# The gating branch's v computed by halves of its features, with all of gelu(v) kept until u's stage

**Profile.** How to read it: one execution, slowest core, us unless ns; L and a number is a source line. 1 busy time by engine, 2 the same in 40 slices (tenths; PEclk the granted TensorE clock), 3 DMA queues, 4 the chain that set the end, 5 groups by cost and what they waited for, 6 DMA issues and landing times.

```text
span 3362.9 us, 57114 instructions; the slowest of 8 cores (3339.1 to 3362.9 us)
## 1 busy us (share of the span) xinstructions
PE 3157.1 (94%) x18462; PEld 1573.8 (47%) x18462; DVE 2062.3 (61%) x3886; ACT 1629.9 (48%) x3986; POOL 1459.2 (43%) x1658
## 2 busy tenths in 40 slices
PE   5789998899999999999999999999999999999787
PEld 2334544445454544445444545444444445444555
DVE  4736657376584748476675657484846566574555
ACT  4414446164453627364554546373635364654462
POOL 3434425346352535445362525353543535252423
PEclk9999999999999999999999999999999999999888
DMA  8898768976787667766564545455455444465876
GB/s 158 205 192 169 162 140 168 184 178 173 164 223 191 183 174 181 176 194 207 179 191 168 152 157 151 157 190 168 163 188 170 145 166 153 150 190 201 263 250 201
DMA packets 173455, 603.24 MB, mean 179 GB/s; under 512 B 92144, under 2 KB 102768, under 8 KB 108016
## 3 DMA queue, kind: packets, MB, share of 16 engines
q1 hardware_dynamic: 154160, 459.07, 41.0%
q0 software_dynamic: 19008, 140.52, 24.6%
HBM read 637.28 MB, written 78.64 MB: 213 GB/s over the span
## 4 chain that ended last, share of the span: by engine, by line
PE 55%; DVE 13%; ACT 9%; DMA 8%; POOL 7%; issue 7%; SPq 1%; POOLq 0%; DVEq 0%; ACTq 0%
PE pb L387 44%; PE pb L394 8%; DMA sb_wb<-wall 6%; POOL sb_xa L1017 2%; DVE sb_st L919 2%; ACT sb_h L624 1%; DVE sb_S L902 1%; POOL sb_kd L1073 1%; DVE sb_x L811 1%; DVE sb_vtok L926 1%; DMA sb_wb<-wsc 1%; DVE sb_fr L842 1%; ACT sb_ktl L677 1%; ACT sb_fr L670 1%; POOL sb_fr L1092 1%
## 5 line engine op out<-in xcount | busy, mean ns | idle before, releaser
L387 PE MATMUL pb<-sb_h,sb_wb 128*128 128x512 bf16 (+1 forms) x6912 | 1516.0, 371 | 83.2 <-DMA sb_wb<-wall 36.3
L387 PEld LDWEIGHTS pb<-sb_h,sb_wb 128*128 128x128 bf16 x6912 | 669.9, 99 | 807.2 <-issue 138.1
L394 PE MATMUL pb<-sb_wb,sb_h 128*128 128x512 bf16 x3264 | 768.7, 386 | 44.4 <-DMA sb_wb<-wall 29.5
L976 DVE SCALAR_TENSOR_TENSOR sb_fr<-sb_fr,pb 128x512 f32<-128x512 f32 (+1 forms) x288 | 189.6, 658 | 631.7 <-PE pb L387 631.7
L394 PEld LDWEIGHTS pb<-sb_wb,sb_h 128*128 128x128 bf16 x3264 | 316.3, 99 | 412.1 <-issue 74.0
L750 ACT ACTIVATE sb_fr<-pb 128x512 f32<-128x512 f32 (+1 forms) x288 | 164.5, 574 | 698.1 <-PE pb L387 562.5
L1092 POOL TENSOR_TENSOR sb_fr<-sb_fr 128x512 f32<-128x512 f32 (+1 forms) x144 | 174.6, 1212 | 534.7 <-DVE sb_fr L845 534.7
L387 PE MATMUL pb<-sb_gu,sb_wb 128*128 128x512 bf16 (+1 forms) x1152 | 260.7, 370 | 4.0 <-DVE sb_gu L967 4.0
L387 PE MATMUL pb<-sb_kdT,sb_wb 128*128 128x512 bf16 (+1 forms) x1152 | 259.5, 368 | 0.0
L1146 POOL TENSOR_TENSOR sb_fr<-sb_fr,sb_gu 128x512 f32<-128x512 f32 (+1 forms) x144 | 160.8, 1117 | 194.3 <-ACT sb_fr L731 194.2
L387 PE MATMUL pb<-sb_vtok,sb_wb 128*128 128x512 bf16 (+1 forms) x1152 | 240.8, 367 | 2.0 <-DVE sb_vtok L978 0.6
(11 more groups left out here) (147 smaller groups left out, 4543.0 us busy)
## 6 DMA issues: line engine op xcount, KB each, us to landing
sb_wb<-wsc SPq DMA_DIRECT2D x314, 1024.0 KB, 6.1
sb_wb<-wall POOLq DMA_DIRECT2D x126, 1024.0 KB, 12.8
wsc<-sb_wb SPq DMA_DIRECT2D x48, 1024.0 KB, 8.2
yp<-sb_x SPq DMA_DIRECT2D x8, 2048.0 KB, 7.5
sb_x<-xp SPq DMA_DIRECT2D x7, 2048.0 KB, 13.0
sb_Bsp<-bspd SPq DMA_DIRECT2D x17, 512.0 KB, 7.9
sb_x<-xp POOLq DMA_DIRECT2D x1, 2048.0 KB, 12.6
sb_x<-spw POOLq DMA_DIRECT2D x1, 2048.0 KB, 21.6
```

The lines of the kernel that those rows point to most:

```text
L387: ins = e.matmul(p_[:, :T], lhsT=w_[:, kc, j * 128:(j + 1) * 128], rhs=src[:, kc, :T], start=kc == 0, stop=kc == 7)
L394: ins = e.matmul(p_[:, :], lhsT=h_[:, kc, tb * 128:(tb + 1) * 128], rhs=w_[:, kc, :], start=kc == 0, stop=kc == 7)
L976: e.scalar_tensor_tensor(out=gate[k % 4][:, :T], in0=gate[k % 4][:, :T], scalar=1.0, in1=pbank[where[("pm", u, k)]][:, :T], op0=ALU.add, o ...
```

**Timings so far.**

| what | value |
|---|---|
| time, median of 3 runs | 3363.87 us |
| the profiled execution's own time | 3364.41 us |
| its span (slowest core) | 3362.9 us |
| spans of the 8 cores | 3339.1 to 3362.9 us |
| TensorE matmuls busy | 3157.1 us, 94% |
| VectorE busy | 2062.3 us, 61% |
| ScalarE busy | 1629.9 us, 48% |
| GpSimd busy | 1459.2 us, 43% |
| chain that ended last: TensorE, VectorE, ScalarE, DMA, GpSimd | 55%, 13%, 9%, 8%, 7% |

**Task.**

```python
h = rms_norm(x, norm_g) * (1 + scale) + shift
u, v, z_a, q, f, i, z_b, g_a, g_b = split(h @ w_in)
u = gelu(u)
v = layer_norm(gelu(v), ln_v_g, ln_v_b)          # over all 1024 features of a token
y_a = gmlp_spatial(u, v, w_s, b_s) * silu(z_a)   # u * (tril(W_s) v + b_s), chunks of 128 tokens
o, s_new = hgrn2_recurrence(silu(q), k(f), i, log_f(f), s0)
y_b = rms_norm_per_head(o) * silu(z_b)
m = sigmoid(g_a) * (y_a @ w_pa) + sigmoid(g_b) * (y_b @ w_pb)
x = x + gate * (m @ w_o)
return x, s_new, v                               # v is an output for the sample streams
```

**Patch.** The groups of v run by halves of the features: all blocks with the first weight block, then all with the second. The first weight block is given back after `NB` groups, and GpSimd asks for the next block then. The whole of gelu(v) is held: for a prompt unit in all eight frames' buffers, for a sample unit in the tile of h that the next unit will use. The normalisation of block tb is done in the odd steps of u's stage (d = 9, 11, 13, 15 for a prompt unit) in place of v's. The discarded output of the squares of o goes into a part of `gu` that u has yet to fill. For the sample units the affine of v on GpSimd comes after the dense stage, and the stores of v and of the states are issued after all of the unit's weight loads; ScalarE waits for the store of v before it goes on to the next unit's h.

```diff
-        gvt = [fr[:, 2:4, :].rearrange("p a b -> p (a b)"), fr[:, 4:6, :].rearrange("p a b -> p (a b)")]
+        gvs = [[hT[i][:, 4 * k:4 * k + 4, :].rearrange("p a b -> p (a b)").bitcast(F32) for k in range(2)] for i in range(2)]
+        junk = [gu[:, 4 + 2 * k:6 + 2 * k, :].rearrange("p a b -> p (a b)").bitcast(F32) for k in range(2)]
...
+        def v_half(u, tb, half):
+            return fr[:, 4 * half + tb, :] if shape_of(UNITS[u][0])["p"] else gvs[(u + 1) % 2][tb][:, half * 512:(half + 1) * 512]
+
+        def v_both(u, tb):
+            return strided(fr[:, tb, :], 0, [(4 * 512, 2), (1, 512)]) if shape_of(UNITS[u][0])["p"] else gvs[(u + 1) % 2][tb].rearrange("p (a b) -> p a b", a=2)
...
@@ pe_prog
-                        if k == 0:
-                            (wa, va), (wc, vc) = weights(), weights()
-                        tok_group(("v", u, k), va if k % 2 == 0 else vc, k // 2, t_gv, t_gv.at(u, k + 1))
-                        if k == 2 * NB - 1:
-                            done(wa)
-                            done(wc)
-                            ada_block(B_V + 1)
+                        if k % NB == 0:
+                            w, w_ = weights()
+                        tok_group(("v", u, k), w_, k % NB, t_gv, t_gv.at(u, k + 1))
+                        if k % NB == NB - 1:
+                            done(w)
+                            ada_block(B_V + k // NB)
@@ act_prog
-                        tb, half = k // 2, k % 2
-                        if tb >= 2:
-                            e.wait_ge(t_vn.sem, t_vn.at(u, tb - 1))
-                        elif not q["p"] and l == 1:
-                            e.wait_ge(d_vo, 32)
-                        e.activation(out=gvt[tb % 2][:, half * 512:(half + 1) * 512], ..., func=AF.Gelu_apprx_tanh)
+                        half, tb = k // NB, k % NB
+                        e.activation(out=v_half(u, tb, half), ..., func=AF.Gelu_apprx_tanh)
...
+                        elif q["p"]:
+                            e.wait_ge(t_vn.sem, t_vn.at(u, k + 1))
                         e.activation(out=E(k % 2)[:, :T], in_=pbank[where[("za", u, k)]][:, :T], func=AF.Silu)
...
-                            e.activation(out=C(n % 2)[:, j * 128:(j + 1) * 128], ..., func=AF.Square, accum_out=ss[:, n, j:j + 1])
+                            e.activation(out=junk[n % 2][:, j * 128:(j + 1) * 128], ..., func=AF.Square, accum_out=ss[:, n, j:j + 1])
...
                     if not split:
+                        e.wait_ge(d_vo, 32)
                         squares(("norm", u + 1), t, u)
@@ dve_prog
-                        tb, half = (d - 1) // 2, (d - 1) % 2
-                        e.bn_stats(st6[:, tb, half], gvt[tb % 2][:, half * 512:(half + 1) * 512])
+                        half, tb = (d - 1) // NB, (d - 1) % NB
+                        e.bn_stats(st6[:, tb, half], v_half(u, tb, half))
...
-                    if d >= 3 and d % 2 == 1 and (d - 3) // 2 < NB:
-                        tb = (d - 3) // 2
+                    if d > 2 * NB and d % 2 == 1 and (d - 2 * NB) // 2 < NB:
+                        tb = (d - 2 * NB) // 2
                         e.wait_ge(t_lv.sem, t_lv.at(u, 2 * tb + 2))
+                        v2, vt = v_both(u, tb), vtok[:, tb, :].rearrange("p (a b) -> p a b", a=2)
                         if q["p"]:
-                            e.tensor_scalar(out=vtok[:, tb, :], in0=gvt[tb % 2], ...)
+                            e.tensor_scalar(out=vt, in0=v2, ...)
...
+                    if not q["p"] and dc == 4:
+                        e.wait_ge(t_vo.sem, t_vo.at(u, 4))
@@ pool_prog
+                    if kind == "v" and k == NB:
+                        casts(u, B_V)
...
-                    if d >= 2 and d % 2 == 0 and (d - 2) // 2 < NB:
-                        tb = (d - 2) // 2
+                    if 0 <= d - NB - 2 < NB:
+                        tb = d - NB - 2
...
+                if not q["p"]:
+                    gv = gvs[(u + 1) % 2]
+                    e.wait_ge(d_bc, 32 * (l + 1))
+                    for tb in range(NB):
+                        e.tensor_tensor(out=gv[tb], in0=gv[tb], in1=bcg, op=ALU.mult)
+                        e.tensor_tensor(out=gv[tb], in0=gv[tb], in1=bcb, op=ALU.add)
@@ sp_prog
-                    if not q["p"] and i == 14:
-                        for tb in range(2):
-                            e.wait_ge(t_vo.sem, t_vo.at(u, 2 * tb + 2))
-                            e.dma_start(out=v_out[l, tb * 128:(tb + 1) * 128, :], in_=gvt[tb])
-                    if not q["p"] and i == 18:
-                        e.wait_ge(t_S.sem, t_S.at(u, 32))
-                        e.dma_start(out=ss_out[l, 0], in_=S[:, l])
...
                     load(2 if i in ADA.get(u, {}) else 1)
+                if not q["p"]:
+                    for tb in range(2):
+                        e.wait_ge(t_vo.sem, t_vo.at(u, 2 * tb + 2))
+                        e.dma_start(out=v_out[l, tb * 128:(tb + 1) * 128, :], in_=gvs[(u + 1) % 2][tb])
+                    e.wait_ge(t_S.sem, t_S.at(u, 32))
+                    e.dma_start(out=ss_out[l, 0], in_=S[:, l])
...
```

More of the change, by code:

```diff
@@ L719, in act_prog @@
                     elif kind == "v":
-                        tb, half = k // 2, k % 2
-                        if tb >= 2:
-                            e.wait_ge(t_vn.sem, t_vn.at(u, tb - 1))
-                        elif not q["p"] and l == 1:
-                            e.wait_ge(d_vo, 32)
-                        e.activation(out=gvt[tb % 2][:, half * 512:(half + 1) * 512], in_=pbank[where[("v", u, k)]][:, :], func=AF.Gelu_apprx_tanh)._wait_ge(full, nfull[("v", u, k)]).then_inc(t_gv.sem, 1)
+                        half, tb = k // NB, k % NB
+                        e.activation(out=v_half(u, tb, half), in_=pbank[where[("v", u, k)]][:, :], func=AF.Gelu_apprx_tanh)._wait_ge(full, nfull[("v", u, k)]).then_inc(t_gv.sem, 1)
                     elif kind == "u":
+                        if k in (4, 6):
+                            e.wait_ge(t_sq.sem, t_sq.at(u, 4 * (NS - 1 + (k - 4) // 2)))
                         e.activation(out=gu[:, k, :T], in_=pbank[where[("u", u, k)]][:, :T], func=AF.Gelu_apprx_tanh)._wait_ge(full, nfull[("u", u, k)]).then_inc(t_gu.sem, 1)
@@ L740, in act_prog @@
                                 e.wait_ge(t_sq.sem, t_sq.at(u, 4 * (n - 2) + j + 1))
-                            e.activation(out=C(n % 2)[:, j * 128:(j + 1) * 128], in_=pbank[where[("o", u, n)]][:, j * 128:(j + 1) * 128], func=AF.Square, accum_out=ss[:, n, j:j + 1]).then_inc(t_sq.sem, 1)
+                            e.activation(out=junk[n % 2][:, j * 128:(j + 1) * 128], in_=pbank[where[("o", u, n)]][:, j * 128:(j + 1) * 128], func=AF.Square, accum_out=ss[:, n, j:j + 1]).then_inc(t_sq.sem, 1)
                 split = u + 1 < NU and UNITS[u + 1][0] != t
@@ L917, in dve_prog @@
                     if 1 <= d <= 2 * NB:
-                        tb, half = (d - 1) // 2, (d - 1) % 2
-                        e.bn_stats(st6[:, tb, half], gvt[tb % 2][:, half * 512:(half + 1) * 512])._wait_ge(t_gv.sem, t_gv.at(u, d)).then_inc(t_bn.sem, 1)
+                        half, tb = (d - 1) // NB, (d - 1) % NB
+                        e.bn_stats(st6[:, tb, half], v_half(u, tb, half))._wait_ge(t_gv.sem, t_gv.at(u, d)).then_inc(t_bn.sem, 1)
                         if half:
-                            e.bn_aggr(mv[:, tb, :], st6[:, tb].rearrange("p k o j -> p (k o) j"))._wait_ge(t_bn.sem, t_bn.at(u, 3 * tb + 2)).then_inc(t_bn.sem, 1)
@@ L922, in dve_prog @@
-                    if d >= 3 and d % 2 == 1 and (d - 3) // 2 < NB:
-                        tb = (d - 3) // 2
+                            e.bn_aggr(mv[:, tb, :], st6[:, tb].rearrange("p k o j -> p (k o) j"))._wait_ge(t_bn.sem, t_bn.at(u, NB + 2 * tb + 1)).then_inc(t_bn.sem, 1)
+                    if d > 2 * NB and d % 2 == 1 and (d - 2 * NB) // 2 < NB:
+                        tb = (d - 2 * NB) // 2
                         e.wait_ge(t_lv.sem, t_lv.at(u, 2 * tb + 2))
+                        v2, vt = v_both(u, tb), vtok[:, tb, :].rearrange("p (a b) -> p a b", a=2)
@@ L925, in dve_prog @@
                         if q["p"]:
-                            e.tensor_scalar(out=vtok[:, tb, :], in0=gvt[tb % 2], scalar1=mv[:, tb, 0:1], scalar2=rsv[:, tb:tb + 1], op0=ALU.subtract, op1=ALU.mult).then_inc(t_vn.sem, 1)
+                            e.tensor_scalar(out=vt, in0=v2, scalar1=mv[:, tb, 0:1], scalar2=rsv[:, tb:tb + 1], op0=ALU.subtract, op1=ALU.mult).then_inc(t_vn.sem, 1)
                         else:
-                            e.tensor_scalar(out=gvt[tb % 2], in0=gvt[tb % 2], scalar1=mv[:, tb, 0:1], scalar2=rsv[:, tb:tb + 1], op0=ALU.subtract, op1=ALU.mult).then_inc(t_vn.sem, 1)
@@ L929, in dve_prog @@
-                            e.tensor_copy(out=vtok[:, tb, :], in_=gvt[tb % 2])._wait_ge(t_vn.sem, t_vn.at(u, 2 * tb + 1)).then_inc(t_vn.sem, 1)
```

(31 more changed lines are left out.)

**After the run.** Faster: a run takes 1.4% less time than it did.

The changed kernel takes 3331.0 us (median of 5 runs, kernel before beside it 3368.01 us). In some executions the cores of one die run at a lower granted clock and the kernel takes some per cent longer; the ratios are of executions without that, and so are the traces. The ratio is 0.9861, 95% interval 0.9834 to 0.9888: 1.4% faster, which is 38 to 56 us of 3368.

The account below looks back on a forecast made before the run. TensorE, busy for 3157.1 of 3362.9 us, sets the end, so only its waits and the clock after them can change. Head gate 11, weights 9 and clock 2 us: 3364 - 11 - 9 - 2 = 3342 us, range 3312 to 3370 us.

Parts of the forecast that it names:

- VectorE's relief: v's stage: normalisations move to u's stage and ScalarE's buffer wait goes; 11 us of the 22.1 us head-gate wait given back.
- the weights: Weight blocks cast in flight: second v block needed four groups later, first freed four earlier; 9 of 65.8 us gained.
- the sample units: Two sample units: affine and stores move behind the gates; their 3 MB may delay the last unit's first weights; priced at nothing.
- the clock: TensorE's clock after waits: 2 us estimated for fewer cases of two groups taking 5.30 us where others take 3.62 us.
- the ground: Units with weights cast in flight: transfers mostly limited by the DMA engines, so only 9 of the 65.8 us taken.
- two reasons: v's stage: four normalisations of 0.81 us a unit leave, and ScalarE's 30.5 us wait for a v buffer is removed.
- The way to the other side: u's stage and last unit: 0.8 us bank wait in each of 18 units, stores 10 us; 3388 us, slower by over 2% 0.03.
- two groups behind a wait in zb: One place behind a wait: two groups (16 matmuls) took 5.30 us, others 3.62 us; 2 us estimated for fewer.

**Why the prediction was right, and where its sizes were wrong.**

The prediction was 22 us of gain, to 3342 us with a range of 3312 to 3370; the kernel stands at 3331.0 us and gained 47 us by the ratio, 37 by the two medians. The direction was right and so were the places where it acts. The price of VectorE's relief came out about right; those of the weights, of the sample units and of the clock were too small.

**The main cause is the order of v by halves of its features, through the weights: about 21 us of the 47.** With both blocks of v awaited before its first group and held to its last, and the rest of the change kept, the kernel was at 0.9922 of the kernel before instead of 0.9861, which is 20.5 us (8 to 33 by the intervals), and all of it in the first units, where weights are cast in flight. The prediction took 9 us of the 65.8 us that PE waited for such weights, on the ground that the transfers of those units are mostly limited by the DMA engines. This step failed. PE's waits for weight blocks, cast or read back, fell from 78.0 to 56.8 us on the mean of the cores. The engines were not always full. Core 1, 100 to 200 us: before, after the change, and with both blocks held (length, then busy us of PE, PEld, DVE, ACT, POOL, then granted clock, DMA share, GB/s):

```profile
100.00:200.00 100.00, 70.80 (x549) 37.80 (x547) 60.25 (x154) 37.12 (x125) 35.45 (x48) 0.88 0.90 193
...
100.00:200.00 100.00, 80.50 (x593) 42.28 (x591) 61.92 (x156) 39.63 (x129) 47.13 (x58) 0.93 1.01 212
...
100.00:200.00 100.00, 74.21 (x561) 39.51 (x559) 63.17 (x155) 37.35 (x124) 39.98 (x52) 0.88 0.90 192
```

The DMA share rises from 0.90 to 1.01 and PE is busy for 80.50 us instead of 70.80; held blocks take the share back to 0.90. A block given back four groups earlier lets the next transfer be asked for in time that had been idle. Where the share was 1.00 before (200 to 300 us on this core) the ground held. With each block awaited late, but both given back late, the first five units were 15 us slower than with the earlier return, so the return carries the larger part; that the later need of the second block pays by itself is not shown.

**VectorE's relief in v's stage was worth about 12 us, and 11 were given.** The prediction gave back half of the 22.1 us in which PE waited for the head gate, the step of VectorE that frees a bank, and named two reasons: four normalisations of 0.81 us leave v's stage, and ScalarE no longer waits 30.5 us for a buffer. The first is the whole of it. With four buffers alone ScalarE stopped waiting and the kernel stood at 1.0016 of before; with the normalisations moved on top of that, units 5 to 15 gained 11.7 us (another 5.1 us in the first five are within the spread of the cores), and the wait fell from 21.6 to 11.0 us. What was left of it lay in four waits of the two sample units, which the normalisation of prompt units cannot reach. So half was the right share by luck: the prediction did not look where the waits lie. In the changed kernel 2.1 us are left. The mechanism is a step that was too long: VectorE needed 5.28 us from one head gate to the next, PE 4.65 us for two groups with the parts of the recurrence between them (the 3.62 us that the prediction set against it are the matmuls of the groups alone). Without the normalisation the step is 4.8 us. Of the 3.2 us that left v's stage in each unit 1.1 us came back.

**The stores of the sample units were priced at nothing; all that was moved in those units gave 11.5 us, and it is the place of the stores that pays there.** The prediction feared for the first weights of the last unit and overlooked that the stores, in the kernel before, stand ahead of six weight loads of the merge in the same queue (core 1, last unit):

```profile
3313.45 3.13 SPq L1248 DMA_DIRECT2D ss_out<-sb_szb  x1
3317.17 22.08 SPq L1185 DMA_DIRECT2D sb_wb<-wsc  x6
```

With the stores early again, and the affine in the dense stage, the two sample units went from 261.2 us (the affine there, the stores behind) to 277.5, by 16.3 us. The affine's own place changed nothing in sum (261.2 and 262.1): what it gave in u and za it took in the merge. Whether the stores' bytes or the queue's waiting ahead of them held up the loads was not separated. Nor is that run an exact return: its affine comes two steps later than in the kernel before, and its two units stand 4.0 us above that kernel's. The three parts, 20.5, 11.7 and 11.5 us, come from different sessions and add to 43.7, near the 45.1 by which the mean span fell.

**The way to the other side came in a small part.** It had the late normalisations cost a bank wait in every unit, and the stores 10 us before the last unit, to 3388 us. The waits for the head gate fell in all prompt units. The first weights of the last unit cost nothing that shows: its first stage is 0.5 us longer than before. But ScalarE must wait for the stores of v before it squares the next unit's input, and PE waits for the sums of these squares. On core 3 after the change, and PE's wait there, 8.7 us in the kernel before:

```profile
ACT sb_xa L645 <- DMA v_out<-sb_h: 10.6, 1, 10.6
...
PE pb L372 <- POOL sb_xa L1031: 13.2, 3, 7.0
```

On the mean of the cores PE's wait rose from 8.7 to 11.7 us, and was 8.8 with the stores early: 3.0 us of the 10 came.

**The clock** was given 2 us, and this was too little. In the rows of 100 to 200 us above, PE was busy for longer after the change and its granted clock was higher (0.93, 0.88 before). On cores 0, 1, 3 and 5 the mean granted clock rose from 0.980 to 0.985 and PE's busy time for the same 18462 matmuls fell from 3150.4 to 3138.7 us. These 11.7 us, an estimate of what the clock gave, are a quarter of the 46.0 us by which the spans of these cores fell, and are contained in the three parts above. The place that the prediction's 2 us rested on, two groups behind a wait in zb, did not change (6.19 us after).

**What to carry to other kernels.**

Where two operand blocks are held for the whole of a stage, order the stage so that one is finished before the other is begun: the earlier return of the first paid here, and only while loads were the limit (21 us in the first units, 1 us in units 5 to 15). Before moving an off-path engine's work, compare its back-to-back step with the step of the engine that sets the end: expect at most the excess back (0.63 us a step here, and 1.1 of the 3.2 us moved in a unit came), and a wait elsewhere on the way, such as one for a buffer, can be worth nothing. Stores belong behind the loads of their queue, unless something waits for them: here that cost 3.0 us.

**What was not expected of the hardware.**

In the profiled execution of the changed kernel, cores 6 and 7 ran for some 160 us (220 to 380 us) at a granted clock of 0.81, less than the 2.4 GHz level and more than 1.2 GHz, while cores 0 and 3 were at 0.91 to 1.00 in the same stretches. Windows of core 7 (length, then busy us of PE, PEld, DVE, ACT, POOL, then granted clock, DMA share, GB/s):

```profile
220.00:240.00 20.00, 20.00 (x78) 8.29 (x77) 5.51 (x8) 2.69 (x5) 1.65 (x3) 0.82 1.01 180
...
260.00:280.00 20.00, 20.00 (x78) 8.29 (x77) 12.87 (x19) 8.84 (x12) 1.58 (x3) 0.81 1.02 191
```

And of core 1:

```profile
220.00:240.00 20.00, 18.37 (x85) 8.05 (x82) 5.13 (x8) 2.98 (x5) 1.05 (x2) 1.00 1.01 190
```

From 220 to 240 us core 7 is busy all the time and does 78 matmuls, where core 1 does 85 in 18.37 us. The first three units took 638.6 and 647.7 us on cores 6 and 7 and 612.0 to 621.6 on the others with complete records, so one of the two set the time of this execution. Before the fall, core 7 had had PE busy for 15.33 of 20 us (200 to 220 us), and its longest wait for cast weights was 9.3 us; other cores had such waits of up to 7.9 us and did not go to 0.81 and stay there. The cause stays open. The Trainium skill, page TensorE: Matmul & The Clock Gate, section Seeing it yourself, names a third state of the clock, 13/16 or 81.2%, set by a peak-current limiter for a whole die; the trace agrees with the figure and not with the die, since cores 4 and 5 stood at 1.00 from 280 to 360 us.

An operation of VectorE with two operands in SBUF took 2.05 us in place of 0.42 beside GpSimd's 2.40 and 2.56 us ones, and the normalisation took 1.61 us in place of 0.81 on core 1 where GpSimd's product of z_b and rstd, 1.04 us, lay beside it. The Trainium skill, page GPSIMD Engine Reference, section Specifications, says that GpSimd's interfaces to SBUF are shared with VectorE, with contention for instructions that have two SBUF inputs or run in a two-port mode. The first of these numbers agrees; the normalisation reads one tensor, and no run here shows in which mode. It cost nothing in u's stage, where PE waited for no head gate, and the 2.05 us stand behind 3.65 us of PE's idle time in the merge of a sample unit.
